# The diagonal of the gated attention's scores as one product of 128 rows and two moving columns

## The diff under test

The four small products (eight passes) of the diagonal become one product (two passes): the stationary tile is the whole 128x128 chunk of `gate`, the moving side is a new 128x2 tile `of_head` with ones in the rows of the first head in column 0 and of the second head in column 1. Both heads' diagonals land in columns 448 and 449 of bank `sc[0]`. The bank of the second head is signalled after the last level product, that of the first after the diagonal; VectorE waits for the first before the two multiplications and for the second behind them. Four memsets at VectorE's start fill `of_head`.

```diff
+        of_head = few[:, 24:26]
...
-                for part in range(2):
-                    keys = slice(64 * part, 64 * part + 64)
-                    for e in range(2):
-                        head = slice(64 * e, 64 * e + 64)
-                        ins = pe.matmul(sc[e][keys, 448:449], gate[head, hp, CH * c + 64 * part:CH * c + 64 * part + 64],
-                                        ones[head, 0:1], start=True, stop=True)
-                        if part == 1:
-                            ins.then_inc(sc_done[e], 1)
+                ins.then_inc(sc_done[1], 1)
+                pe.matmul(sc[0][:, 448:450], gate[:, hp, tok], of_head, start=True, stop=True).then_inc(sc_done[0], 1)
...
+                dve.wait_ge(sc_done[0], use)
                 for e in range(2):
-                    dve.wait_ge(sc_done[e], use)
-                    steps.mark(dve.tensor_scalar(probs[:, CH * e:CH * e + CH], ident[:, :], sc[e][:, 448:449],
+                    steps.mark(dve.tensor_scalar(probs[:, CH * e:CH * e + CH], ident[:, :], sc[0][:, 448 + e:449 + e],
                                                  None, ALU.mult))
+                dve.wait_ge(sc_done[1], use)
...
+            dve.memset(few[0:64, 24:25], 1.0)
+            dve.memset(few[64:128, 24:25], 0.0)
+            dve.memset(few[0:64, 25:26], 0.0)
+            dve.memset(few[64:128, 25:26], 1.0)
```

## The program it belongs to

```python
b = jnp.cumsum(a_, axis=2)
diff = b[:, :, :, None, :] - b[:, :, None, :, :]
decay = jnp.exp(jnp.where(causal[:, :, None], diff, -jnp.inf))
scores = jnp.einsum('bhik,bhjk,bhijk->bhij', q_, k_, decay)
o_intra = jnp.einsum('bhij,bhjv->bhiv', scores, v_)
```

## Where the time went without the edit

| | |
|---|---|
| time, median of 3 runs | 2074.1 us (2073.32 to 2076.65) |
| span of the profiled execution | 2073.1 us |
| instructions | 28942, of them 11360 TensorE products |
| TensorE busy | 99% of the span, granted clock 9 tenths or more in every slice |
| VectorE, ScalarE, GpSimd busy | 67%, 48%, 24% |
| diagonal products (line 553) | 256 instructions, 193 ns median, between 106.5 and 770.3 us |

### Its profile

The page is one execution under the profiler, slowest core; times in us unless marked ns, Lnnn a source line. Parts: engine busy times, 40 slices in busy tenths (PEclk is TensorE's granted clock), DMA queues, the critical chain, the costliest instruction groups (busy, mean ns, idle before and its releaser), DMA issues. The chain is left out here.

```text
span 2073.1 us, 28942 instructions
## 1 busy us (share of the span) xinstructions
PE 2050.5 (99%) x11360; PEld 1678.8 (81%) x11360; DVE 1395.7 (67%) x1969; ACT 993.8 (48%) x1339; POOL 488.9 (24%) x537
## 2 busy tenths in 40 slices
PE   9999999999999999999999999999999999999998
PEld 8778788878887888788888888888788888778887
DVE  6687568656856698766657767566485645965477
ACT  5444544454444457655556545455333333633333
POOL 3000000000000013244301344345696600810000
PEclk9999999999999999999999999999999999999999
DMA  6144252425142524466666777868968555666664
GB/s 186 53 121 120 64 170 56 133 61 173 52 123 64 181 72 153 154 211 211 215 214 203 279 259 248 279 244 293 335 206 292 194 195 190 223 225 194 194 220 163
DMA packets 244327, 374.34 MB, mean 181 GB/s; under 512 B 18032, under 2 KB 119504, under 8 KB 244192
## 3 DMA queue, kind: packets, MB, share of 16 engines
q1 hardware_dynamic: 213536, 275.82, 41.2%
q0 software_dynamic: 30656, 96.67, 14.3%
HBM read 272.81 MB, written 99.61 MB: 180 GB/s over the span
## 5 line engine op out<-in xcount | busy, mean ns | idle before, releaser
L1751 DVE TENSOR_TENSOR w_lo<-w_b,w_hi 128x1024 fp32r<-128x1024 f32 x142 | 207.3, 1464 | 202.3 <-ACT w_hi L1718 202.3
L1751 DVE TENSOR_TENSOR w_lo<-raw,w_hi 128x1024 fp32r<-128x1024 f32 x142 | 198.9, 1405 | 119.0 <-ACT w_hi L1718 118.7
L1718 ACT ACTIVATE w_hi<-raw 128x1024 fp32r<-128x1024 f32 x142 | 150.2, 1059 | 217.8 <-PE main L71 86.9
L1718 ACT ACTIVATE w_hi<-w_b 128x1024 fp32r<-128x1024 f32 x142 | 150.0, 1057 | 173.9 <-PE aux L71 73.3
L69 PE MATMUL main<-xT_lo,w_hi 128*128 128x512 f32 x512 | 210.5, 411 | 0.0
L71 PE MATMUL main<-xT_hi,w_hi 128*128 128x512 f32 x512 | 200.1, 391 | 0.0
L70 PE MATMUL main<-xT_hi,w_lo 128*128 128x512 f32 x512 | 199.7, 390 | 0.0
L1130 DVE TENSOR_TENSOR w_lo<-raw,w_hi 128x1024 fp32r<-128x1024 f32 x114 | 138.8, 1222 | 89.1 <-ACT w_hi L805 87.4
L69 PE MATMUL sc<-x_lo,w_hi 128*128 128x512 f32 x448 | 174.4, 389 | 1.8 <-DVE z L2214 1.8
L70 PE MATMUL sc<-x_hi,w_lo 128*128 128x512 f32 x448 | 174.3, 389 | 0.0
L71 PE MATMUL sc<-x_hi,w_hi 128*128 128x512 f32 x448 | 174.3, 389 | 0.0
(11 more groups left out here) (305 smaller groups left out, 4667.7 us busy)
## 6 DMA issues: line engine op xcount, KB each, us to landing
raw<-in_w_in_dram SPq DMA_DIRECT2D x80, 512.0 KB, 3.8
h_dram<-z SPq DMA_DIRECT2D x64, 512.0 KB, 4.3
raw<-h_dram SPq DMA_DIRECT2D x112, 256.0 KB, 2.7
w_b<-h_dram SPq DMA_DIRECT2D x112, 256.0 KB, 2.7
h_dram<-h_s SPq DMA_DIRECT2D x48, 512.0 KB, 3.8
raw<-in_w_out_dram SPq DMA_DIRECT2D x32, 512.0 KB, 3.7
raw<-in_w_ff_dram SPq DMA_DIRECT2D x32, 512.0 KB, 6.4
w_b<-in_w_ff_dram SPq DMA_DIRECT2D x32, 512.0 KB, 4.7
```

Source lines behind the costliest of these rows:

```text
L1718: act.activation(hi, slot_tile(ff, m), ACT.Copy).then_inc(ff.hi_done, 1)
L1751: dve.tensor_tensor(lo, slot_tile(ff, m), hi.bitcast(F32), ALU.subtract).then_inc(ff.lo_done, 1)
```

## Expected

The prediction took TensorE to bound the kernel: two wide passes for eight small ones, 0.05 us later in each of 32 calls, add 1.6 us to 2074.1 us. Forecast 2075.5 us, 2071.5 to 2079.0 us in 8 cases of 10.

## On the chip

The kernel needs nearly the same time, 0.22% more.

The kernel with the change took 2078.59 us (median of 10 runs, 2075.86 to 2082.22), the kernel before beside it 2072.85 us (median of 10, 2071.53 to 2076.65). The ratio is 1.0022, with a 95% interval of 1.0014 to 1.003: 4.6 us slower (2.9 to 6.2 us). The two medians lie 5.7 us apart, which is inside that interval. The difference is small, and clear of the noise.

What follows compares the result with a forecast made beforehand.

Steps and rivals of the forecast that it cites:

- TensorE bounds the kernel, and VectorE's slack takes the rest: Whole kernel: TensorE busy 99% of the span; a diagonal a tenth of a microsecond earlier or later ends in slack.
- Two wide passes cost 0.08 us each: New diagonal product in each call: two wide passes at 0.08 us each, an estimate between 0.11 us and half of that.
- Taking out eight small passes gives back 0.11 us a call: Diagonal in each call: without the eight small passes, the first wide load would start near 114.62 us, not 114.73 us.
- The sum, 1.6 us slower: End-to-end time: 0.05 us later in each of 32 calls, 1.6 us on 2074.1 us, about 2075.5 us.
- The sign: End-to-end time: slightly slower, by 1.6 us; faster by over 0.2% got 0.07, slower by over 0.2% got 0.13.
- The prediction's upper case, 0.11 us a pass: Wide diagonal passes at 0.11 us each: the projection goes on at 114.84 us, 0.11 us later than before the change.
- the case with the largest chance, within 0.2%: End-to-end time: changed kernel within 0.2% of the kernel before, chance 0.80.
- The strongest way to slower: Wide diagonal passes don't overlap with neighbours: 0.38 us in place of 0.11 us, 32 times, adds 8.6 us, giving 2082.7 us.

## Looking back

### Why the prediction was nearly right, and what it mis-sized

The main cause of the measured outcome is TensorE's own order: with the wide diagonal product a call of the scores holds TensorE for 1.52 us, with the four small ones 1.36 us, and 32 times 0.16 us is 5.1 us; measured were 4.6 us (2.9 to 6.2). Of the 0.16 us, some 0.10 us are the wide product's greater length (0.22 us, where the eight small passes alone hold 0.12 us), and some 0.06 us a gap behind the level products that the small passes had in part filled.

- *TensorE bounds the kernel, and VectorE's slack takes the rest.* Right. With the four small products put back and every other part of the change kept, the kernel took 2075.91 us beside 2075.04 us, a ratio of 1.0007 (0.9998 to 1.0017). The new signals, the memsets and VectorE's order of waits cost nothing that could be told, though up to 3.5 us isn't excluded: in the profiled executions with them TensorE waited 0 to 2.0 us for VectorE's last copy of the scores, in those without them not at all.
- *Two wide passes cost 0.08 us each, an estimate between 0.055 and 0.11 us.* This term was mis-sized. They cost 0.11 us each in the trace, the same with 2 moving columns as the neighbouring products have with 128. Without the product a call took 1.30 us, with it 1.52 us, with it twice 1.75 us; the kernel with it twice was 12.0 us slower than before. What these passes have in common is the load of a 128x128 stationary tile: in the rows of a call such loads start 0.11 us apart, whether the products have 2 or 128 moving columns, and so do those of the projection's first two products, which have 512. Eight passes on 64x64 tiles with one moving column took 0.11 us where they stood ahead of the levels; if the four tiles work side by side, an estimate from that is 0.055 us for a round of four, half as long for half the columns. So the load is the likely limit of such a short product here; no run changed the columns of the stationary tile alone. The Trainium skill, page "TensorE: Matmul & The Clock Gate", section "LDWEIGHTS (loading the stationary operand)", says that a load's time goes by the columns of the stationary tile, P / 1.2 ns; for 128 columns that is an estimate of 107 ns. The trace agrees in the 0.11 us from load to load, not in the 0.19 us that a single load takes in its records.
- *Taking out eight small passes gives back 0.11 us a call.* Too much: they held 0.06 us (1.36 us with them, 1.30 us without any diagonal). The prediction let the first wide load start 0.02 us after the last small load, as it did behind the one-column passes. Behind the level products with their 64 columns it starts 0.07 us after it, and the one-column passes had been filling that gap. With the small products moved ahead of the levels the gap came back, and a call took 1.41 us with the same passes. The Trainium skill, page "TensorEngine Tiling (Array Packing)", section "Key Properties", says that a change of the tiling mode drains TensorE. The trace fits that, with 0.07 us from the last small load's end to the first wide load behind 64 columns and 0.02 us behind one; that the gap is this drain, no run shows.
- *The sum, 1.6 us slower, called no difference that counts.* The sign held, and so did the mechanism but for the gap; 2078.59 us lies in the range of 2071.5 to 2079.0 us. But 0.05 us a call was 0.16 us: paid 0.22 and not 0.16 us, got back 0.06 and not 0.11 us. (The sum's own figure is 2074.1 + 1.6 = 2075.7 us; the forecast says 2075.5.) The prediction's upper case, 0.11 us a pass, would have given 3.5 us, and with the gap of 0.05 us a call 5.1 us. So the case with the largest chance, within 0.2%, was just missed: 1.0022 is over it, though its interval (1.0014 to 1.003) holds both sides. That the time still lies in the range is in part luck: the kernel before came out at 2072.85 us in ten runs, and the sum started from 2074.1 us; with the 5.7 us between the medians on top of that, the time would have been 2079.8 us, outside it.
- *The strongest way to slower: wide passes that hold 0.19 us each, 8.6 us.* It didn't happen. A load's own length in the trace is 0.19 us, but loads of successive wide passes start 0.11 us apart.

### What to carry to other kernels

Count a product with few moving columns by the load of its stationary tile, and not by those columns or by the number of instructions: here eight 64x64 loads that overlapped each other (15 ns apart) were cheaper than two 128x128 loads of 0.11 us, although the wide form had a quarter of the instructions and computed the same sums. Where 64x64 tiles give way to 128x128 ones, try the small products with the fewest moving columns last, where they can fall into the gap: here that saved 0.05 us a call (1.36 beside 1.41 us). And price such a change by the starts of the neighbours in one call, times the number of calls; two whole profiles differed by 1.0 us where the medians differed by 5.7 us.

### What the runs showed of the hardware that was not expected

The same eight small passes cost 0.12 us of a call ahead of the level products (1.41 to 1.42 us beside 1.30 us without any diagonal) and 0.06 us behind them (1.36 us). And a wide two-pass product with 2 moving columns takes as long as one with 128: 0.22 us in both cases.
